# Expert stage of a two-block model on one core: the first head's gelus moved one query head up, buffers of the second head matched to the order in which they come free, one quarter of the last head moved to TensorE

## The chip, the cores and the metric

The kernel runs on one core of a Trainium2 chip. The metric is the time of one execution on the device in microseconds (us), as the median of three runs. One further execution was recorded by the hardware profiler; the rows below come from it.

## The reference

256 tokens of width 1024 go through two transformer-like blocks. All of the first block (gated linear attention, a grouped state-space layer, a feed-forward part) and the mixing and cross-attention parts of the second lie before the change. The change is in the last part, a product-key expert layer (PEER), in float32:

```python
def peer_ffn(xn, w_pq, sub_keys1, sub_keys2, expert_down, expert_up):
    def block(xb):                                   # 128 tokens
        qh = (xb @ w_pq).reshape(T, P_HEADS, 2, P_KEY_DIM)
        s1 = einsum('thd,nd->thn', qh[:, :, 0], sub_keys1)
        s2 = einsum('thd,nd->thn', qh[:, :, 1], sub_keys2)
        v1, i1 = top_k(s1, 16);  v2, i2 = top_k(s2, 16)
        ...                                          # best 16 of the 256 sums, their expert numbers
        g = softmax(top_s)
        u = expert_down[eidx]                        # (128, 8 heads, 16, 1024)
        a = gelu(einsum('thkd,td->thk', u, xb))
        return einsum('thk,thkd->td', g * a, expert_up[eidx])
```

So each of 256 tokens has 8 heads with 16 experts of 16,384, and each expert is one row of `expert_down` and one of `expert_up`, 1024 numbers each. After it come the residual addition and a last RMS norm.

## The kernel before

The program is written engine by engine, with semaphores between the engines; each engine runs its list in order.

**Groups and rows.** The expert stage works in 16 groups `g = 0..15`: block of 128 tokens `t = g // 8`, head `h = g % 8`. A group has 16 rows `i` (the 16 experts of each token). For a row, GpSimd issues one indirect DMA (`gathers_pool`, L1623) that brings, for each of the 128 tokens, its expert's `expert_down` and `expert_up` row side by side into one pair buffer, 128 x 2048 numbers (`GPAIR[b]`). There are 16 pair buffers. Nine of them (`SOON`) are free when the stage begins; the other seven lie on tensors that the query heads still use (three slots of `feat`, four of the weight ring) and come free when TensorE has computed the last scores (semaphore `s_ps`, value 9).

**What happens to a row.** VectorE multiplies the first half with the tokens and sums (`down_dve`, L1636, "a dot"). ScalarE applies gelu to the dots of one step (L1527), VectorE forms the coefficients (`coef_dve`, L1646), and the second half is added to the output with its coefficient. That is done either on VectorE (`up_dve`, L1670, "an update", into one of two accumulators ACC and ACB in turn), or on TensorE (`weigh`, L1460) for the rows called turned: ScalarE builds a diagonal matrix from the coefficient (L1535, slot `SLOT[i]` of `DIAG`) and TensorE multiplies the row with it into PSUM, four matmuls for a row. When a row has been used, its buffer may be filled again (`used(g, i)`, semaphores `s_usev` and `s_uset`).

**Steps.** A group runs in four steps of four rows (`STEPS`): dots of the step, one of four parts of the routing (top-k) of group g + 2, coefficients, updates. Nine of the 16 rows of a group are turned. Group 0 has other steps (`STEPS0`): only its last has turned rows. The last group (`STEPS1`) splits its last four rows into two steps of two that use VectorE and only ACC; `both` adds ACB to ACC ahead of them, and `close(1)` (L1687) adds what TensorE has summed in PSUM, between the dots and the coefficients of its step 3.

**Order around group 0.** While VectorE starts with group 0, TensorE still computes queries and scores of heads 1 to 7 (L886, L1442), and ScalarE copies them out (L1046, L1504), one head after the other. ScalarE's work for group 0 (exp of the gates, gelu of step q) is placed by hand behind the score copies of heads 3, 5, 6 and 7.

**Order of the buffers.** In group 0, row i goes into soon-buffer `i % 9`; in later groups row i goes into buffer i, and buffers 0 to 8 are the soon ones. Group 1's gather i waits for the last row of group 0 in that buffer, so 0 to 6 wait for rows 9 to 15, 7 and 8 for rows 7 and 8, and 9 to 15 for the last scores; GpSimd issues them in the order of i.

**Weights.** The query weights come in eight chunks of 1 MB on SP's queue, four buffers deep, the last ones while the first gathers run.

## Time and profile before

| | |
|---|---|
| median of three runs | 1691.73 us (1690.54 to 1692.25) |
| the profiled execution | 1693.7 us, span of its records 1692.0 us |
| busy: TensorE / VectorE / ScalarE / GpSimd | 1334.1 / 972.2 / 332.6 / 494.9 us |
| DMA: moved, mean | 389.75 MB, 230 GB/s over the span |
| gathers (GpSimd's DMA queue) | 270.16 MB |
| chain that ended last | PE 52%, DMA 24%, DVE 15% |

How to read the rows: times are us from the start of the span unless marked ns. PE is TensorE's matmul part, PEld its weight load, DVE is VectorE, ACT ScalarE, POOL GpSimd, SP SyncE. L1636 is line 1636 of the kernel. A row of a timeline gives the start, the duration, engine, line, operation, output and input, and in brackets how long the engine had been idle and what released it. Successive instructions of VectorE overlap by some hundredths of a microsecond, so the step from one start to the next is what an instruction costs. PEclk is the granted clock of TensorE as a share of 2.4 GHz. DMA share is the mean busy share of the 16 DMA engines; it can come out at 1.01.

### The profile page before, as it was taken

What the parts mean: (1) busy time and instruction counts of PE and PEld (TensorE: products, weight loads), DVE (VectorE), ACT (ScalarE), POOL (GpSimd) and SP (SyncE); (2) the same over time, 40 slices, a digit from 0 to 9 for tenths busy, and PEclk for the clock granted to TensorE, in tenths of its full rate; (3) what the DMA queues carried; (4) which work ended last, traced back from release to release, by engine and by line L of the source; (5) the groups of instructions that cost most, each with busy time, mean ns of one, the idle gap of its engine ahead of it and who ended that gap; (6) DMA issues with size and microseconds to landing.
All of it is one profiled execution on the core that took longest, in us unless ns stands there. A gap on an engine that the chain in (4) does not pass through costs nothing.

```text
span 1692.0 us, 14526 instructions
## 1 busy us (share of the span) xinstructions
PE 1334.1 (79%) x5214; PEld 943.3 (56%) x5214; DVE 972.2 (57%) x1844; ACT 332.6 (20%) x658; POOL 494.9 (29%) x389
## 2 busy tenths in 40 slices
PE   7999999999699999999598988566556555556654
PEld 5665678888588888888477877322222222222211
DVE  7799973121300010310631246988889899889877
ACT  2444321411100000111411211111111121112111
POOL 2477650000000000000000013575555555545550
PEclk9999999999899999999789989877777878777787
DMA  6221232244244434242123238899999999999995
GB/s 231 75 83 68 75 124 101 100 175 149 75 150 149 174 136 159 104 151 103 46 75 103 90 121 364 337 422 422 421 421 422 422 421 422 422 421 421 421 422 219
DMA packets 55918, 389.75 MB, mean 230 GB/s; under 512 B 6336, under 2 KB 7680, under 8 KB 9136
## 3 DMA queue, kind: packets, MB, share of 16 engines
q0 software_dynamic: 37216, 270.16, 38.6%
q1 hardware_dynamic: 16560, 115.48, 19.2%
q10 hardware_dynamic: 2080, 3.31, 0.5%
q8 instruction: 36, 0.59, 0.1%
q14 instruction: 26, 0.21, 0.0%
HBM read 387.88 MB, written 1.05 MB: 230 GB/s over the span
## 4 chain that ended last, share of the span: by engine, by line
PE 52%; DMA 24%; DVE 15%; POOL 4%; issue 3%; ACT 2%; ACTq 0%; DVEq 0%
PE psD L886 16%; DMA feat<-in_expert,arena 12%; DMA ring<-in_expert,arena 11%; PE psD L932 7%; PE psD L341 7%; PE psD L837 5%; PE psD L902 3%; PE psD L1034 2%; POOL feat L1623 2%; PE psN L294 2%; POOL ring L1623 1%; DVE feat L1670 1%; DVE arena L575 1%; DVE feat L493 1%; PE psD L830 1%
## 5 line engine op out<-in xcount | busy, mean ns | idle before, releaser
L886 PE MATMUL psD<-feat,ring 128*128 128x256 f32 (+1 forms) x1248 | 278.5, 385 | 13.2 <-DVE feat L328 6.0
L886 PEld LDWEIGHTS psD<-feat,ring 128*128 128x128 f32 x1248 | 239.3, 193 | 49.6 <-issue 13.0
L1623 POOL DMA_INDIRECT arena<-in_expert,arena x102 | 138.2, 1355 | 215.6 <-DVE arena L1603 56.2
L1835 POOL DMA_DIRECT2D arena<-in_sub x1 | 0.6, 591 | 603.3 <-ACT feat L1345 603.3
L837 PE MATMUL psD<-feat,ring 128*128 128x256 f32 (+1 forms) x576 | 138.2, 396 | 3.0 <-ACT feat L872 3.0
L1636 DVE CUSTOM_DVE_ANT_0 arena<-arena,feat 128x1024 f32<-128x1024 f32 x102 | 120.8, 1221 | 11.4 <-DMA arena<-in_expert,arena 11.3
L837 PEld LDWEIGHTS psD<-feat,ring 128*128 128x128 f32 x576 | 109.2, 194 | 30.7 <-issue 10.6
L1460 PE MATMUL psB<-arena 128*128 128x512 f32 x96 | 71.0, 897 | 69.4 <-ACT arena L1535 69.4
L1623 POOL DMA_INDIRECT feat<-in_expert,arena x77 | 111.1, 1442 | 49.1 <-issue 14.9
L932 PE MATMUL psD<-feat,ring 128*128 128x256 f32 x512 | 110.9, 379 | 1.1 <-ACT feat L943 1.1
L341 PE MATMUL psD<-feat,ring 128*128 128x256 f32 x512 | 110.8, 379 | 0.0
L1636 DVE CUSTOM_DVE_ANT_0 feat<-feat 128x1024 f32<-128x1024 f32 x77 | 93.0, 1223 | 30.0 <-DMA feat<-in_expert,arena 30.0
L932 PEld LDWEIGHTS psD<-feat,ring 128*128 128x128 f32 x512 | 97.2, 190 | 14.7 <-issue 1.5
L341 PEld LDWEIGHTS psD<-feat,ring 128*128 128x128 f32 x512 | 97.3, 190 | 13.2
L1623 POOL DMA_INDIRECT ring<-in_expert,arena x60 | 78.9, 1314 | 68.2 <-DVE feat L1670 23.1
L1460 PE MATMUL psY<-arena 128*128 128x512 f32 x44 | 39.0, 986 | 66.5 <-ACT arena L1535 66.5
L1527 ACT ACTIVATE arena<-arena 128x4 f32<-128x4 f32 (+1 forms) x65 | 13.3, 205 | 391.0 <-DVE arena L1636 391.0
L1460 PEld LDWEIGHTS psB<-arena 128*128 128x128 f32 x96 | 25.2, 281 | 108.8 <-ACT arena L1535 75.6
L1636 DVE CUSTOM_DVE_ANT_0 ring<-ring,feat 128x1024 f32<-128x1024 f32 x60 | 71.3, 1222 | 16.9 <-DMA ring<-in_expert,arena 16.9
L1460 PE MATMUL psB<-ring,arena 128*128 128x512 f32 x56 | 40.1, 881 | 46.7 <-ACT arena L1535 46.7
L1535 ACT ACTIVATE arena<-ident,arena 128x128 f32<-128x128 f32 x135 | 46.0, 393 | 116.6 <-DVE arena L1646 116.6
L1982 DVE TENSOR_TENSOR feat<-feat x16 | 11.1, 692 | 98.6 <-ACT feat L891 98.6
(489 smaller groups left out, 2207.6 us busy)
## 6 DMA issues: line engine op xcount, KB each, us to landing
ring<-in_w SPq DMA_DIRECT2D x108, 1024.0 KB, 4.8
arena<-in_expert,arena POOLq DMA_INDIRECT x102
feat<-in_expert,arena POOLq DMA_INDIRECT x77, 28.7
feat<-in_xT SPq DMA_DIRECT2D x2, 544.0 KB, 4.3
arena<-in_w_akv POOLq DMA_DIRECT2D x1, 1024.0 KB, 5.8
feat<-in_memT ACTq DMA_DIRECT2D x1, 1024.0 KB, 7.5
out<-feat SPq DMA_DIRECT2D x4, 256.0 KB
ring<-in_expert,arena POOLq DMA_INDIRECT x60, 27.9
```

What stands on the lines that cost most here:

```text
L294: mm = nc.tensor.matmul(psN[:, 0:T], ones[:, :], SQ[:, k, 0:T], start=(k == 0), stop=(k == KT - 1))
L341: mm = nc.tensor.matmul(psD[:, 2 * (j % 2) + m, 0:T], ring[:, j, k, m * P:(m + 1) * P], x[:, k], start=(k == 0), stop=(k == KT - 1))
L493: link(nc.vector.scalar_tensor_tensor(out=TURN, in0=TURN, scalar=MAGIC, in1=PROD, op0=ALU.subtract, op1=ALU.subtract))
L837: mm = nc.tensor.matmul(psD[:, m, 0:x.shape[2]], ring[:, slot, k, m * P:(m + 1) * P], x[:, k], start=(k == 0), stop=(k == KT - 1))
L886: mm = nc.tensor.matmul(psD[:, 2 * (c % 2) + m, 0:T], ring[:, j % RING, k, m * P:(m + 1) * P], x[:, k], start=(k == 0), stop=(k == KT - 1))
L902: mm = nc.tensor.matmul(psD[:, 2 * (c % 2) + m, 0:T2], ring[:, c % RING, k, m * P:(m + 1) * P], YSB[:, k], start=(k == 0), stop=(k == KT - 1))
L932: mm = nc.tensor.matmul(psD[:, 2 * half + m, 0:T], ring[:, kg, k, m * P:(m + 1) * P], x[:, KT * kg + k], start=(kg == 0 and k == 0), stop= ...
L1034: mm = nc.tensor.matmul(psD[:, 2 * (c % 2) + g, 0:CW], x[:, k, g * P:(g + 1) * P], ring[:, c % RING, k, :], start=(k == 0), stop=(k == KT ...
L1460: mm = nc.tensor.matmul(sums[t][half][:, 0:512], DIAG[:, SLOT[i]], row, start=first, stop=True, skip_group_check=True)
L1535: nc.scalar.activation(DIAG[:, k], ident[:, :], ACT.Identity, scale=COEF[:, t, c:c + 1]).then_inc(s_diag, 1)
L1623: (nc.gpsimd.indirect_dma_start(GPAIR[b], None, a["expert"], bass.IndirectOffsetOnAxis(ap=EID[:, t, c:c + 1], axis=0)) .then_inc(s_gb[b], 16))
L1636: (nc.vector.tensor_tensor_reduce(row, row, XTOK[:, t], 1.0, 0.0, ALU.mult, ALU.add, AD[:, t, c:c + 1]) .then_inc(s_usev, 1))
```

## The change

- ScalarE's work for the four steps of group 0 stands behind the score copies of heads 2, 4, 5 and 7 in place of 3, 5, 6 and 7.
- `SOON` becomes a list: it names, for each of the nine soon-buffers, the row that has it from group 1 on. Rows 0 to 8 of group 0 go into the buffers of rows 2, 3, 4, 12, 13, 14, 15, 0 and 1, and rows 9 to 15 into the first seven of them again. So group 1's gathers 0 to 4 wait for rows 7 to 11 of group 0, its gathers 5 to 11 for the last scores, and its gathers 12 to 15 for rows 12 to 15. What each gather waits for is now taken from a table of each buffer's last user.
- In the last group, all four rows of the third step (8 to 11) are turned; rows 8 and 10 get two diagonal slots of their own. `both` moves from behind the third step's updates to behind the second's.

```diff
--- before.py
+++ after.py
@@ -53,10 +53,10 @@
 
 STEPS = [([0, 1, 2, 3], [1, 3]), ([4, 5, 6, 7], [5, 6, 7]), ([8, 9, 10, 11], [9, 11]), ([12, 13, 14, 15], [13, 15])]
 STEPS0 = [(rows, []) for rows, _ in STEPS[:3]] + STEPS[3:]
-STEPS1 = STEPS[:3] + [([12, 13], []), ([14, 15], [])]
-SLOT = {i: k for k, i in enumerate(i for _, turned in STEPS for i in turned)}
-NT = len(SLOT)
-SOON = 9
+STEPS1 = STEPS[:2] + [([8, 9, 10, 11], [8, 9, 10, 11]), ([12, 13], []), ([14, 15], [])]
+NT = sum(len(turned) for _, turned in STEPS)
+SLOT = {i: k for k, i in enumerate([i for _, turned in STEPS for i in turned] + [8, 10])}
+SOON = [2, 3, 4, 12, 13, 14, 15, 0, 1]
 
 MQK_SCALE = MQK ** -0.5
 MAGIC = 1.5 * 2.0 ** 23
@@ -1005,16 +1005,16 @@
     GT = carve([2, PH, PTOP])
     GM = carve([2 * PH])
     AD = carve([2, PH * PTOP])
-    DIAG = carve([NT, P])
+    DIAG = carve([len(SLOT), P])
     COEF = carve([2, PH * PTOP])
     ACB = VT[:, 2]
     GFIN = rmask[:, 0:D]
     FS = carve([2, 4])
 
     slot = lambda v: v.rearrange("p k t -> p (k t)")[:, 0:2 * D]
-    GPAIR = [carve([2 * D]) for _ in range(6)] + [VT[:, 0:2].rearrange("p a d -> p (a d)"), slot(SQ), slot(ZS)]
-    assert len(GPAIR) == SOON
-    GPAIR += [slot(feat[:, i]) for i in (1, 3, 4)] + [slot(ring[:, j]) for j in range(RING)]
+    soon = [carve([2 * D]) for _ in range(6)] + [VT[:, 0:2].rearrange("p a d -> p (a d)"), slot(SQ), slot(ZS)]
+    late = [slot(feat[:, i]) for i in (1, 3, 4)] + [slot(ring[:, j]) for j in range(RING)]
+    GPAIR = [soon[SOON.index(i)] if i in SOON else late.pop(0) for i in range(PTOP)]
     assert len(GPAIR) == PTOP
 
     (s_mem, s_kv, s_c2, s_if, s_ifl, s_conv, s_silu, s_mrow, s_acol, s_acs, s_rb, s_em, s_dt, s_de, s_ms2, s_pt,
@@ -1377,13 +1377,14 @@
             NCOEF[_g, _q] = len(NCOEF) + 1
 
     def pair(g, i):
-        return i % SOON if g == 0 else i
+
+        return SOON[i % len(SOON)] if g == 0 else i
 
     def filled_pair(g, i):
 
         if g == 0:
-            return i // SOON + 1
-        return g + sum(j % SOON == i for j in range(PTOP))
+            return i // len(SOON) + 1
+        return g + sum(pair(0, j) == i for j in range(PTOP))
 
     def used(g, i):
 
@@ -1503,8 +1504,8 @@
             nc.scalar.wait_ge(s_ps, h + 2)
             (nc.scalar.activation(SCO[:, :, 2 * h:2 * h + 2], psB[:, h % 2].rearrange("p (t x n) -> p t x n", t=2, x=2),
                                   ACT.Identity).then_inc(s_psc, 1))
-            if h in (3, 5, 6, 7):
-                coefficients(0, (3, 5, 6, 7).index(h))
+            if h in (2, 4, 5, 7):
+                coefficients(0, (2, 4, 5, 7).index(h))
         for g in range(1, 2 * PH):
             for q in range(len(steps(g))):
                 coefficients(g, q)
@@ -1606,19 +1607,17 @@
     def gathers_pool():
 
 
+        last = {}
         for g in range(2 * PH):
             t, h = g // PH, g % PH
             nc.gpsimd.wait_ge(s_eid, g + 1)
             for i in range(PTOP):
                 b = pair(g, i)
-                if g == 0 and i >= SOON:
-                    nc.gpsimd.wait_ge(*used(0, i - SOON))
-                if g == 1 and i < SOON:
-                    nc.gpsimd.wait_ge(*used(0, i + SOON if i + SOON < PTOP else i))
-                if g == 1 and i == SOON:
+                if b in last:
+                    nc.gpsimd.wait_ge(*used(*last[b]))
+                elif g:
                     nc.gpsimd.wait_ge(s_ps, PH + 1)
-                if g > 1:
-                    nc.gpsimd.wait_ge(*used(g - 1, i))
+                last[b] = g, i
                 c = h * PTOP + i
                 (nc.gpsimd.indirect_dma_start(GPAIR[b], None, a["expert"],
                                               bass.IndirectOffsetOnAxis(ap=EID[:, t, c:c + 1], axis=0))
@@ -1716,7 +1715,7 @@
                     close(0)
                 if g == PH and q == 1:
                     scale(0)
-                if g == PH - 1 and q == 3 or g == 2 * PH - 1 and q == 2:
+                if g == PH - 1 and q == 3 or g == 2 * PH - 1 and q == 1:
                     both(g, q)
         scale(1)
```

## Rows read from the trace of the kernel before

**Rows 1.** The page's second part, the span in 40 equal slices: DMA share, tenths.

```profile
DMA  6221232244244434242123238899999999999995
```

**Rows 2.** Windows: busy us (count) per engine, then PEclk, DMA share, GB/s.

```profile
1010.00:1051.00 41.00, 34.79 (x167) 29.60 (x167) 26.11 (x79) 8.55 (x15) 13.86 (x12) 0.96 0.99 406
1051.00:1079.00 28.00, 19.35 (x82) 14.79 (x81) 27.57 (x43) 6.37 (x12) 11.67 (x7) 0.84 0.63 232
1079.00:1669.00 590.00, 342.78 (x560) 135.93 (x558) 519.86 (x1091) 100.81 (x250) 319.90 (x236) 0.78 1.01 421
1669.00:1678.00 9.00, 4.25 (x10) 1.44 (x8) 8.59 (x12) 1.10 (x4) 0.00 (x0) 0.97 0.16 65
...
1051.00:1055.00 4.00, 4.00 (x20) 3.54 (x19) 3.88 (x5) 0.00 (x0) 1.80 (x2) 1.00 0.02 10
```

**Rows 3.** VectorE's waits, 1080 us to the end: total, times, longest.

```profile
DVE feat L1636 <- DMA feat<-in_expert,arena: 30.0, 35, 1.3
```

**Rows 4.** Timeline of GpSimd: start, duration, operation, idle before and its releaser.

```profile
1043.00 1.99 POOL L1623 DMA_INDIRECT arena<-in_expert,arena  x1 [0.30 <-issue]
1052.89 1.75 POOL L1623 DMA_INDIRECT arena<-in_expert,arena  x1 [7.91 <-DVE feat L1670]
...
1065.80 1.24 POOL L1623 DMA_INDIRECT arena<-in_expert,arena  x1 [7.63 <-DVE VT L1670]
...
1075.99 1.75 POOL L1623 DMA_INDIRECT arena<-in_expert,arena  x1 [4.32 <-DVE feat L1670]
1079.00 1.01 POOL L1623 DMA_INDIRECT arena<-in_expert,arena  x1 [1.26 <-PE psN L1460]
```

**Rows 5.** Timeline of ScalarE, first query heads.

```profile
1022.15 0.60 ACT L1504 ACTIVATE feat<-psB 128x512 f32<-128x512 f32 x1 [1.31 <-PE psB L1442]
...
1032.65 0.60 ACT L1504 ACTIVATE feat<-psB 128x512 f32<-128x512 f32 x1 [1.31 <-PE psB L1442]
...
1036.17 0.20 ACT L1527 ACTIVATE arena<-arena 128x4 f32<-128x4 f32 x1
...
1041.47 0.60 ACT L1504 ACTIVATE feat<-psB 128x512 f32<-128x512 f32 x1 [1.31 <-PE psB L1442]
...
1050.78 0.20 ACT L1527 ACTIVATE arena<-arena 128x4 f32<-128x4 f32 x1
```

**Rows 6.** Timeline of VectorE, groups 0 and 1.

```profile
1024.21 1.23 DVE L1636 CUSTOM_DVE_ANT_0 arena<-arena,feat 128x1024 f32<-128x1024 f32 x1 [1.12 <-DMA arena<-in_expert,arena]
...
1027.91 0.29 DVE L1566 FIND_INDEX8 arena<-arena,feat 128x8 uint32<-128x128 f32 x1
...
1056.13 1.22 DVE L1636 CUSTOM_DVE_ANT_0 feat<-feat 128x1024 f32<-128x1024 f32 x1
...
1062.29 0.22 DVE L1646 SCALAR_TENSOR_TENSOR arena<-arena 128x4 f32<-128x4 f32 x1
...
1067.34 1.22 DVE L1636 CUSTOM_DVE_ANT_0 arena<-arena,feat 128x1024 f32<-128x1024 f32 x1
...
1082.34 1.23 DVE L1636 CUSTOM_DVE_ANT_0 arena<-arena,feat 128x1024 f32<-128x1024 f32 x1 [1.99 <-DMA arena<-in_expert,arena]
...
1093.25 1.22 DVE L1636 CUSTOM_DVE_ANT_0 feat<-feat 128x1024 f32<-128x1024 f32 x1 [0.53 <-DMA feat<-in_expert,arena]
```

**Rows 7.** One line of the code, L1623, 1017.5 to 1018 us.

```profile
DMA to landing us min/median/max: 17.5/19.0/20.6
```

**Rows 8.** Timeline of TensorE, scores of the last query head.

```profile
1066.76 1.13 PE L1442 MATMUL psB<-arena,feat 128*128 128x128 f32 x8 [0.78 <-ACT feat L1046]
```

**Rows 9.** Timeline of VectorE, end of the kernel.

```profile
1668.85 1.23 DVE L1636 CUSTOM_DVE_ANT_0 feat<-feat 128x1024 f32<-128x1024 f32 x1 [1.26 <-DMA feat<-in_expert,arena]
...
1676.69 1.28 DVE L1687 TENSOR_TENSOR feat<-feat,psB 128x512 f32<-128x512 f32 x2
```

**Rows 10.** Matmuls of the weighing, L1460, in two windows: ns min/median/max, first and last start.

```profile
L1460 PE MATMUL psB<-arena x4: 1057/1057/1219, 1661.1 to 1663.8; 128*128 128x512 f32 x4
...
L1460 PE MATMUL psB<-feat,arena x8: 592/592/697, 1671.1 to 1674.2; 128*128 128x512 f32 x8
```

## Prediction

> **What bounds the kernel now.** I read the page's slices first: from the slice that begins near 1100 us nearly every tenth of the DMA row is a 9 [rows 1]. So the expert stage is a transfer stage. The windows make that exact: from 1079 to 1669 us the 16 DMA engines stand at a share of 1.01 and move 421 GB/s, while GpSimd issues 236 gathers [rows 2]. One gather is 128 x 2048 x 4 bytes = 1.049 MB, which is 2.49 us at 421 GB/s, and 590 / 236 is 2.50 us. VectorE is the next candidate: 519.9 of these 590 us (88%) [rows 2]. But it waits for gathers to land, 35 times for one kind of buffer alone, 30.0 us in all [rows 3]. DMA sets this stretch.
>
> Inside that stretch no reordering can win anything. What is left is where DMA is not busy: before 1079 us, and after the last gather has landed. From 1010 to 1051 us DMA is full as well (406 GB/s, share 0.99), because the last query weights load beside the first gathers. From 1051 to 1079 us it moves only 232 GB/s, and from 1051 to 1055 us next to nothing on any engine (10 GB/s) [rows 2]. The loss is 28 x (1 - 232/421) = 12.6 us. GpSimd's timeline names the cause: it waits 7.91, 7.63 and 4.32 us for VectorE's updates before it may refill a buffer [rows 4]. The updates are late because their gelu is: it sits on ScalarE behind the scores of query heads 3 and 5 (score copies at 1032.65 and 1050.29, gelus at 1036.17 and 1050.78) [rows 5].
>
> **Head, gelus and buffers.** No operation is added to group 0; only places change. I walk through the new order with durations of before.
>
> Step 0. The fourth dot starts at 1024.21 and group 2's first routing part ends at 1028.20 (1027.91 + 0.29) [rows 6]. The gelu now follows head 2's score copy (1022.15). Before, it came 3.52 us after such a copy (1032.65 to 1036.17) [rows 5]: 1025.7 us, so it hides under the routing and the updates start near 1028.5 in place of 1036.9. The second and later gathers into used buffers (numbers 9 to 12) go out from about 1030 in place of 1038. This alone gives DMA nothing: it is full until 1051 anyway. It moves VectorE forward.
>
> Step 1. Of gathers 6 and 7 the second lands 20.6 us after its issue at 1017.88, at 1038.5 [rows 7], so dot 7 ends near 1039.7 and the dots no longer hold the gelu. It now follows head 4's copy (1041.47) at 1041.96 (0.49 behind, as 1050.78 behind 1050.29), 8.8 us earlier. GpSimd refilled 2.11 us after this gelu (1050.78 to 1052.89) [rows 4, 5]: gather 13 goes at 1044.1, seven us before DMA runs dry. The updates end 5.35 us behind the gelu (1050.78 to 1056.13) [rows 5, 6], at 1047.3.
>
> Step 2. Four dots and the routing part take 6.16 us (1056.13 to 1062.29), coefficient and four updates 5.05 us (1062.29 to 1067.34) [rows 6]. So coefficients come at 1053.5 and updates end at 1058.5. The gelu stands behind head 5's copy (ends 1050.9), earlier than the dots (1051.9): no wait. Under the new mapping group 1 takes its buffers as they come free: its gather 0 needs update 7 (1047.3), gathers 1 to 4 need updates 8 to 11 (1055.8 to 1058.5). Even at the longest issue here, 1.99 + 0.30 us [rows 4], the fourth goes out by 1062.7. Gathers 5 to 11 need only TensorE's last scores, whose wait is at 1067.9 (1066.76 + 1.13) [rows 8]. They used to stand behind gathers 3 to 8, of which the third needed step 3's first update. SP's last weight loads wait on TensorE alone, whose heads don't move, and they are issued while DMA is full in both versions.
>
> DMA then: dry at 1051 before, now eight gathers follow (13, 14, 15 and group 1's 0 to 4), to 1051 + 8 x 2.49 = 1070.9. Group 1's gather 5 goes out at 1068.2. A lone gather took 6.35 us from issue to the dot that waited for it (1075.99 to 1082.34) [rows 4, 6]: 1074.5, against 1073.4 by the queue. I take the later: gather 7 lands at 1074.5 + 2 x 2.49 = 1079.5. Before, VectorE waited for that same gather until 1093.25 [rows 6]. The gain is 13.7 us by this chain, and 12.6 by the bytes. The difference is that a gather counts as landed when the slowest of 16 engines has done its share. After 1669 us the traffic sinks to 65 GB/s but goes on to 1678 [rows 2], so such an engine exists. I take 13.1.
>
> The Trainium skill ("DMA: Bandwidth & Descriptors", Latency and other measured facts) says that DMA engines 7 and 15 are usually slower than the others in traces. The trailing 65 GB/s agrees with a few engines behind; by that alone the sum would use 13.7.
>
> **Does the gain reach the end?** VectorE must follow. Before, it began group 1's fourth dot at 1082.34. Now step 3's dots start at 1058.5 and end at 1063.1, its routing part at 1065.3, and gelu and coefficients wait for head 7's score copy (1067.9 + 0.6) to 1068.9. Two own updates end at 1071.6, and the fourth dot of group 1 starts at 1075.0. That is 7.3 us earlier, not 13.7, so VectorE lags DMA by some 6 us more. Its work is 0.88 x 39.8 = 35 us in a group for which DMA takes 39.8, so it catches up 4 to 5 us per group, done in two groups of the fourteen left. Cover for the lag is the queue of issued gathers. Cost 0.
>
> **Tail, third quarter on TensorE.** Removed from VectorE after the last group's third quarter: two updates (2.4 us). Moved ahead of it: the addition of the two accumulators, 1.2 us, now before dot 8. The next dots wait for their gathers anyway (10 and 11 land 2.49 us apart, the last at 1668.85) [rows 9], so this costs 0. Added to ScalarE: two diagonals, 0.35 us each, hidden behind TensorE. Added to TensorE: two rows of four matmuls. The closing additions wait for all of them. Before, they started at 1676.69 with no wait named [rows 9]. TensorE's eight matmuls start from 1671.1 to 1674.2 and take 0.592 us each, so 0.443 apart, at granted clock 0.97 in that stretch [rows 2, 10]. Sixteen end at 1671.1 + 15 x 0.443 + 0.59 = 1678.3. VectorE, with dots 12 and 13 done by about 1675, waits for that. What follows (last coefficients, four updates, two dots, norm, output) keeps its length. So the tail becomes 1678.35 - 1676.69 = 1.7 us longer: the 3.6 us saved on VectorE turn into a longer wait for TensorE. Bounds: -1.6 if TensorE's rows were free (gather 13 lands at 1668.85 + 2 x 2.49 = 1673.8, its dot ends at 1675.0, the additions start at 1675.1), +8.9 at the low clock, where the spacing is (1663.8 - 1661.1) / 3 = 0.90 us [rows 10] and sixteen take 14.5 us.
>
> **Sum.** -13.1 + 1.7 = -11.4 us. The profiled execution, 1693.7 us with a span of 1692.0, would become 1682.3. It stands 2.0 above the median of the runs, 1691.73, which becomes 1680.3.
>
> **Rivals.**
> A. VectorE sets the pace after the head. For: 88% busy, and it gains only 7.3 us. Against: its waits on DMA [rows 3]. Time: 1691.7 - 7.3 + 1.7 = 1686.1.
> B. TensorE falls to the low clock in the last rows. For: it was there at 1661 to 1664, in the same group [rows 10]. Against: the rows that end just before keep it high, and the new work has no gap. In full: 1680.3 + 7.2 = 1687.5; half of it, 1683.9.
> C. GpSimd cannot issue fast enough while VectorE is busy. Issue lengths from 1.0 to 1.99 us in one timeline show that something lengthens them; at 2.29 us each, idle included, they still stay below 2.49. Should each of the eleven gathers 5 to 15 take twice the 1 us lengthening more, 3.3 us, DMA loses 11 x 0.8 = 9 us: 1689.3, no measurable change. The Trainium skill ("SBUF — State Buffer", SBUF: two separate sides) warns that VectorE in a two-port mode locks GpSimd out of writing descriptors, and that DMA then sits idle; it would make this rival, and the 1.0 against 1.99 us agrees with its direction.
> D. The other side, slower: ScalarE, in order, is held in step 2's gelu by dot 11 and can't copy query head 6 (wanted at 1057.2), so every later score and group 1's gather 5 slip. It begins 5.2 us after dot 11's forecast end. Each us beyond costs one; the gain is gone at 5.2 + 11.4 = 16.6 us, slower by over 0.2% at 20. For: the gelu now stands ahead of the queries. Against: the dot's gather is issued 8 us earlier than before.
> E. The change doesn't reach DMA: the first gelu still waits for table loads or dots, and only the new mapping acts. Gathers 5 to 11 of group 1 then start at 1068.2 in place of 1082.8, but behind gathers 1 to 4, which need step 2 at its old time (from 1063.7). The hole at 1051 stays, 4 us, the rest closes mostly: 1684.
>
> **How the numbers follow.** Forecast (1678 to 1682.5) 0.66, A 0.09, B 0.06, E 0.07, C 0.04, D 0.04, more gain than forecast 0.04. 0.2% is 3.4 us, about what a measurement of this kernel can tell from no change. Faster are all but C and D: 0.92. C is the same, 0.04; D slower, 0.04. The range begins at 1676.5 (tail free, 13.7 gained: 1691.7 - 13.7 - 1.6 = 1676.4) and ends at 1687 (A, E and most of B within). Outside stay C, D and the end of B, about 1 in 10; small slips of the forecast's own case fall inside.
>
> **What would show it.** Right: DMA share near 1 from 1010 us without a hole; gelus near 1026 and 1042; GpSimd waiting at most until 1068.2 for TensorE's scores; the fourth dot of group 1 near 1075, its gather no longer awaited; VectorE's waits on DMA back by group 3; in the tail an idle of 3 us before the closing additions, put down to TensorE. Wrong: a hole before 1070; the sixteen matmuls at 1.06 us each; query heads later than before; or a DMA share below 1 in groups 1 to 3 (A).

## The result, and the profile after

The changed kernel takes 1686.02 us (median of 7 executions, 1682.0 to 1687.66) against 1690.54 us for the kernel before (median of 7, 1686.86 to 1692.25). The ratio is 0.9972 with a 95% interval of 0.9959 to 0.9985: about 4.7 us faster, 2.5 to 6.9 by the interval. The forecast was 11.4 us. The sign held and the median lies within the range, but less than half of the gain came.

The profiled execution of the changed kernel took 1687.66 us (span 1685.9); that of the kernel before took 1693.7 (span 1692.0). I cut both spans at the same four events: the stage's first gather, VectorE's dot of the last group's row 11, the start of the closing additions, the end.

| stretch, us | before | after | forecast of the difference |
|---|---|---|---|
| start to the first gather | 1008.88 | 1011.56 | 0 |
| first gather to dot of row 11 | 659.97 | 646.79 | -13.1 |
| dot of row 11 to closing additions | 7.84 | 12.31 | +1.7 |
| closing additions to the end | 15.31 | 15.24 | 0 |
| sum (span) | 1692.0 | 1685.9 | -11.4 |

Against this one execution the head's term looks exact. But nothing in the first stretch was changed, and it differs by 2.7 us; and the third grew by 4.5 in place of 1.7. Whether 13.1 is the gain of an ordinary execution is a separate question, which the experiments answer with no.

**DMA** in the changed kernel (columns as in [rows 2]; the windows are those, the last one ends earlier):

```profile
1010.00:1051.00 41.00, 36.03 (x177) 30.86 (x176) 32.83 (x88) 9.52 (x17) 16.78 (x16) 0.96 0.96 388
1051.00:1055.00 4.00, 4.00 (x24) 3.59 (x23) 4.00 (x7) 0.60 (x1) 3.69 (x2) 1.00 1.02 424
1051.00:1079.00 28.00, 22.21 (x111) 17.65 (x109) 26.38 (x53) 7.06 (x14) 18.23 (x12) 1.00 1.01 421
1079.00:1660.00 581.00, 342.95 (x540) 134.57 (x540) 517.22 (x1079) 100.82 (x250) 312.47 (x230) 0.77 1.01 421
```

The stretch that moved 232 GB/s before [rows 2] moves 421, and the hole from 1051 to 1055 us is gone.

**GpSimd**, timeline of the changed kernel, its waits in group 0 and 1 (compare [rows 4]):

```profile
1034.64 1.21 POOL L1622 DMA_INDIRECT arena<-in_expert,arena  x1 [11.89 <-DVE feat L1667]
...
1047.43 1.75 POOL L1622 DMA_INDIRECT arena<-in_expert,arena  x1 [6.81 <-DVE feat L1669]
...
1058.64 1.74 POOL L1622 DMA_INDIRECT feat<-in_expert,arena  x1 [3.64 <-DVE feat L1669]
...
1069.58 0.94 POOL L1622 DMA_INDIRECT feat<-in_expert,arena  x1 [3.38 <-PE psB L1443]
```

The first is gather 9, then 13, then group 1's gather 1, then its gather 5. The last one waits for TensorE's scores of the last head, 58.0 us after the first gather (1011.56); forecast were 59.3 (1068.2 - 1008.9).

**ScalarE, VectorE and TensorE**, timelines of the changed kernel, query heads 2 to 4 and the steps of group 0 (compare [rows 5], [rows 6], [rows 8]):

```profile
1021.74 0.60 ACT L1505 ACTIVATE feat<-psB 128x512 f32<-128x512 f32 x1 [1.31 <-PE psB L1443]
...
1030.41 0.20 ACT L1528 ACTIVATE arena<-arena 128x4 f32<-128x4 f32 x1 [5.16 <-DVE arena L1635]
1030.52 0.58 ACT L1046 ACTIVATE feat<-psD 128x512 f32<-128x512 f32 x1
...
1043.82 0.20 ACT L1528 ACTIVATE arena<-arena 128x4 f32<-128x4 f32 x1 [0.32 <-DVE arena L1635]
```

```profile
1029.14 1.22 DVE L1635 CUSTOM_DVE_ANT_0 arena<-arena,feat 128x1024 f32<-128x1024 f32 x1 [3.39 <-DMA arena<-in_expert,arena]
...
1033.61 0.75 DVE L1667 TENSOR_SCALAR feat<-arena 128x1024 f32<-128x1024 f32 x1
...
1061.87 1.22 DVE L1635 CUSTOM_DVE_ANT_0 arena<-arena,feat 128x1024 f32<-128x1024 f32 x1
...
1076.21 1.21 DVE L1635 CUSTOM_DVE_ANT_0 arena<-arena,feat 128x1024 f32<-128x1024 f32 x1
```

```profile
1031.24 1.71 PE L1443 MATMUL psB<-arena,feat 128*128 128x128 f32 x8 [2.63 <-ACT feat L1046]
1032.75 8.20 PE L886 MATMUL psD<-feat,ring 128*128 128x256 f32 x32
...
1068.18 1.13 PE L1443 MATMUL psB<-arena,feat 128*128 128x128 f32 x8 [0.78 <-ACT feat L1046]
```

Step 0 did not go as forecast. The gelu's table load ends by 1025.2 us (1023.96 + 1.28), but dot 3 waits 3.39 us for its gather and starts at 1029.14, so the gelu comes at 1030.41. ScalarE works in order: head 3's copy stands behind that gelu and starts at 1030.52, its matmuls having ended at 1028.6. TensorE is idle for 2.63 us, and head 4's matmuls take 8.20 us. This is rival D's mechanism, at step 0 where I had not looked for it. It cost DMA nothing here, which stood at a share of 1.01 from 1051 us on.

**The tail**, VectorE and then TensorE in the changed kernel (compare [rows 9], [rows 10]):

```profile
1658.35 1.23 DVE L1635 CUSTOM_DVE_ANT_0 ring<-ring,feat 128x1024 f32<-128x1024 f32 x1 [1.20 <-DMA ring<-in_expert,arena]
...
1670.66 1.28 DVE L1686 TENSOR_TENSOR feat<-feat,psB 128x512 f32<-128x512 f32 x2 [6.15 <-PE psB L1461]
```

```profile
1649.65 6.98 PE L1461 MATMUL psB<-feat,arena 128*128 128x512 f32 x12 [3.03 <-ACT arena L1536]
1660.57 10.06 PE L1461 MATMUL psB<-ring,arena 128*128 128x512 f32 x16 [3.93 <-ACT arena L1536]
```

The closing additions waited 6.15 us for TensorE. (A float32 matmul of the program stands in the trace as two records. The counts of eight, twelve and sixteen here, as in the prediction, are records: four for each row.) The sixteen matmuls took 10.06 us, where 7.2 were forecast; TensorE had been idle for 3.93 us ahead of them, and the granted clock from 1660 to 1669 us was 0.64.

### The profile page after: what moved, and what is told of

Same layout as the page of the kernel before. It is cut to its first block, busy times and chain, and to the rows that moved or that the text cites. A ratio compares the mean times of both kernels' runs of the same rounds, so it can differ in the third digit from the quotient of the medians.

```text
span 1685.9 us, 14542 instructions
## 1 busy us (share of the span) xinstructions
PE 1344.0 (80%) x5222; PEld 948.1 (56%) x5222; DVE 968.7 (57%) x1842; ACT 332.9 (20%) x660; POOL 495.9 (29%) x389
## 4 chain that ended last, share of the span: by engine, by line
PE 53%; DMA 24%; DVE 16%; POOL 3%; ACT 2%; issue 2%; ACTq 0%; DVEq 0%
PE psD L886 15%; DMA ring<-in_expert,arena 13%; DMA VT<-in_expert,arena 10%; PE psD L932 7%; PE psD L341 7%; PE psD L837 5%; PE psD L902 3%; PE psD L1034 2%; PE psN L294 2%; POOL ring L1622 2%; PE psB L1461 1%; DVE ring L1635 1%; DVE feat L1669 1%; DVE arena L575 1%; DVE feat L493 1%
## 5 line engine op out<-in xcount | busy, mean ns | idle before, releaser
L886 PE MATMUL psD<-feat,ring 128*128 128x256 f32 (+1 forms) x1248 | 279.2, 386 | 13.2 <-DVE feat L328 6.0
L1622 POOL DMA_INDIRECT arena<-in_expert,arena x102 | 142.8, 1400 | 174.2 <-DVE arena L1604 56.2
L1461 PE MATMUL psB<-feat,arena 128*128 128x512 f32 x128 | 83.4, 811 | 64.6 <-ACT arena L1536 64.6
L1622 POOL DMA_INDIRECT feat<-in_expert,arena x77 | 92.4, 1200 | 108.2 <-DVE feat L1669 31.6
L1622 POOL DMA_INDIRECT ring<-in_expert,arena x60 | 92.4, 1540 | 47.1 <-DVE feat L1669 15.3
L341 PEld LDWEIGHTS psD<-feat,ring 128*128 128x128 f32 x512 | 97.3, 190 | 13.2
L1461 PEld LDWEIGHTS psB<-feat,arena 128*128 128x128 f32 x128 | 31.0, 255 | 113.0 <-ACT arena L1536 71.6
L1461 PE MATMUL psY<-feat,arena 128*128 128x512 f32 x56 | 43.1, 862 | 54.0 <-ACT arena L1536 54.0
L1461 PE MATMUL psB<-arena 128*128 128x512 f32 x60 | 45.5, 901 | 44.6 <-ACT arena L1536 44.6
```

Of the source, the lines that this page charges most:

```text
L341: mm = nc.tensor.matmul(psD[:, 2 * (j % 2) + m, 0:T], ring[:, j, k, m * P:(m + 1) * P], x[:, k], start=(k == 0), stop=(k == KT - 1))
L886: mm = nc.tensor.matmul(psD[:, 2 * (c % 2) + m, 0:T], ring[:, j % RING, k, m * P:(m + 1) * P], x[:, k], start=(k == 0), stop=(k == KT - 1))
L1461: mm = nc.tensor.matmul(sums[t][half][:, 0:512], DIAG[:, SLOT[i]], row, start=first, stop=True, skip_group_check=True)
L1622: (nc.gpsimd.indirect_dma_start(GPAIR[b], None, a["expert"], bass.IndirectOffsetOnAxis(ap=EID[:, t, c:c + 1], axis=0)) .then_inc(s_gb[b], 16))
```

## The experiments

All are timed against the kernel before, run on the same chip as the variant; the chips differ from round to round. The early part of the kernel (first stretch) lay between 1006.1 and 1011.6 us in eighteen profiles, whatever the kernel, so single times scatter by about 5 us. I therefore give three things for each: the ratio, and from its one profile the second stretch (first gather to dot of row 11) and the third (to the closing additions).

| kernel | ratio, 95% interval | median us | second | third | matmuls of the last step that has any |
|---|---|---|---|---|---|
| before, again | 1.0001, 0.9993 to 1.001 | 1689.62 | 655.01 | 7.84 | 8 in 5.40 us |
| before, third | 1.0003, 0.9993 to 1.0013 | 1689.69 | 655.90 | 7.84 | 8 in 5.40 |
| changed, again | 0.9972, 0.9961 to 0.9983 | 1685.58 | 646.28 | 10.87 | 16 in 8.62 |
| changed, third | 0.9970, 0.9962 to 0.9979 | 1684.72 | 646.32 | 10.85 | 16 in 8.60 |
| head only | 0.9934, 0.9920 to 0.9948 | 1678.07 | 646.88 | 7.83 | 8 in 3.70 |
| head again | 0.9942, 0.9927 to 0.9957 | 1679.77 | 647.90 | 7.84 | 8 in 5.40 |
| tail only | 1.0020, 1.0009 to 1.0031 | 1693.40 | 654.86 | 11.09 | 16 in 8.83 |
| gelus only | 0.9987, 0.9977 to 0.9997 | 1687.24 | 653.11 | 7.84 | 8 in 3.70 |
| buffers only | 0.9959, 0.9946 to 0.9972 | 1682.04 | 648.82 | 7.84 | 8 in 5.40 |
| before with a made stall | 1.0014, 1.0003 to 1.0025 | 1690.67 | 658.55 | 7.84 | 8 in 5.40 |
| head with a made stall | 0.9940, 0.9927 to 0.9953 | 1679.45 | 646.47 | 7.84 | 8 in 5.40 |
| warm tail | 0.9959, 0.9943 to 0.9975 | 1682.13 | 646.64 | 9.39 | 16 in 7.13 |
| accumulators joined early | 0.9945, 0.9933 to 0.9957 | 1680.04 | 646.42 | 7.35 | 8 in 5.08 |
| the same, closed late | 0.9949, 0.9936 to 0.9962 | 1681.54 | 646.23 | 11.99 | 8 in 5.21 |
| changed, closed late | 0.9932, 0.9919 to 0.9945 | 1679.06 | 646.86 | 12.29 | 16 in 10.03 |
| changed, closed late, again | 0.9947, 0.9933 to 0.9961 | 1680.59 | 646.79 | 12.33 | 16 in 10.07 |

Theory 1 at the start: the head gains 13 us in every execution, and the tail gives back most of it. Theory 2: the head gains less in ordinary executions, the tail costs 1.7. Theory 3: the tail costs the 4.5 us of the profile.

**Head only**: the changed kernel without its tail (the two places that matter; the two extra diagonal slots go too).

```diff
-STEPS1 = STEPS[:2] + [([8, 9, 10, 11], [8, 9, 10, 11]), ([12, 13], []), ([14, 15], [])]
+STEPS1 = STEPS[:3] + [([12, 13], []), ([14, 15], [])]
-                if g == PH - 1 and q == 3 or g == 2 * PH - 1 and q == 1:
+                if g == PH - 1 and q == 3 or g == 2 * PH - 1 and q == 2:
```

> The changed kernel with its tail undone: the last group's third step again has rows 9 and 11 on TensorE and 8 and 10 on VectorE. Theory 1 (the head gains about 13 us in every execution, the tail gives most of it back because TensorE's sixteen last matmuls run at the low clock in many executions): 12 to 14 us faster than before, near 1677.5. Theory 2 (the head gains less in ordinary executions than in the profiled one, the tail costs only the 1.7 us of the prediction): 5 to 7 us faster, near 1684. Theory 3 (the tail costs the 4.5 us that the profile of the changed kernel shows): about 9 us faster, near 1681.5.

Measured: 11.2 us faster (8.8 to 13.5), between the theories. The tail is that of before: 7.83 us to additions that wait for nobody (VectorE's timeline).

```profile
1655.59 1.23 DVE L1635 CUSTOM_DVE_ANT_0 ring<-ring,feat 128x1024 f32<-128x1024 f32 x1 [1.25 <-DMA ring<-in_expert,arena]
...
1663.42 1.28 DVE L1686 TENSOR_TENSOR feat<-feat,psB 128x512 f32<-128x512 f32 x2
```

**Tail only**, the reverse edit on the kernel before.

> The kernel before with only the tail changed (rows 8 to 11 of the last group on TensorE, accumulators joined a step earlier). Theory 1: 6 to 9 us slower than before. Theory 2: 1 to 2 us slower. Theory 3: 4 to 5 us slower. In the profile the sixteen matmuls take between 7.2 us (high clock) and 14.5 us (low clock), and VectorE waits for them ahead of L1687.

Measured: 3.4 us slower (1.5 to 5.2), third stretch 11.09, 3.25 longer. Theory 1's 6 to 9 us is out. Its second stretch, 654.86 us, brought the surprise: the head of the kernel before, unchanged, 5.1 us shorter than in the first profile.

**The changed kernel again.**

> The changed kernel once more, for a second profile and more times. All theories: ratio near 0.997, 4 to 6 us faster. Theory 1: the duration of the last sixteen matmuls differs from the 10.06 us of the first profile. Theory 2: the gathers' landing against the start of the stage is earlier than before by clearly less than 13 us.

Measured: 5 us faster than before, sixteen matmuls in 8.62 us, second stretch 646.28. That is what every changed head gives, so the part that varied was before's.

**What the first profile of before had of its own.** TensorE's timeline in that execution, heads 2 and 3:

```profile
1010.04 7.07 PE L886 MATMUL psD<-feat,ring 128*128 128x256 f32 x32
1020.98 1.13 PE L1442 MATMUL psB<-arena,feat 128*128 128x128 f32 x8 [3.87 <-issue]
1021.95 8.76 PE L886 MATMUL psD<-feat,ring 128*128 128x256 f32 x32
```

Head 2's matmuls end at 1017.11, but its scores start at 1020.98, and 3.87 us of idle go to no engine that the profile shows. Head 3's take 8.76 us. Two other engines wait for the same matmuls, ScalarE for its copy and SP for its next weight load, and both go on only 3.1 to 3.3 us after their end:

```profile
1020.24 0.60 ACT L1046 ACTIVATE feat<-psD 128x512 f32<-128x512 f32 x1 [9.40 <-remote]
...
1020.38 0.33 SPq L1770 DMA_DIRECT2D ring<-in_w  x1
```

In the third profile ScalarE follows 0.04 us and SP 0.18 us behind them (1018.59 and 1018.73 against 1018.55). So what came late in the first was what TensorE's head 2 signals, and not ScalarE alone; why, the trace does not show. In the third profile of before TensorE does heads 2 and 3 in the usual step of 8.8 us:

```profile
1011.48 7.07 PE L886 MATMUL psD<-feat,ring 128*128 128x256 f32 x32
1019.33 1.13 PE L1442 MATMUL psB<-arena,feat 128*128 128x128 f32 x8 [0.78 <-ACT feat L1046]
1020.30 7.07 PE L886 MATMUL psD<-feat,ring 128*128 128x256 f32 x32
```

> The kernel before once more, for a second profile of it. Theory H (before's head depends on when TensorE finishes its query heads, the changed one's doesn't: in the first profile TensorE lost 5 us at heads 2 and 3, so that execution overstates the gain): if TensorE's heads follow each other every 8.8 us here, from the stage's first gather to the dot of the last group's row 11 it takes about 655 us; if TensorE stalls again, up to 660. Theory 2 (first profile typical): 660 us whatever TensorE does. Ratio 1 by all.

> The kernel before, third profile. If TensorE's stall at query head 2 is rare: 655 us from the first gather to the dot of row 11, and query heads 8.8 us apart. If it is common: 658 to 660. Ratio 1.

Measured: 655.01 and 655.90 us, heads 8.8 us apart in both. With tail only that makes three profiles of the old head at 655 to 656 and one at 660. The stretch from 1051 to 1079 us moved 300 GB/s in the second profile, not 232 [rows 2]. By the prediction's own reckoning that is 28 x (1 - 300/421) = 8.0 us lost, not 12.6 (9.1 in the third profile, at 284 GB/s):

```profile
1051.00:1079.00 28.00, 15.55 (x69) 11.28 (x68) 25.45 (x56) 5.97 (x12) 13.29 (x10) 0.85 0.77 300
```

**A made stall.** Four matmuls (eight records) ahead of head 2's scores, in the kernel before and in the one with only the changed head.

```diff
             nc.tensor.wait_ge(s_dev, FIRST["pq"] + h + 1)
+            if h == 2:
+                for _ in range(4):
+                    nc.tensor.matmul(psD[:, 2, 0:512], ident[:, :], GFIN[:, 0:512], start=True, stop=True)
```

> The kernel before with four more matmuls of 512 columns (3.5 us at the high clock, into a bank of PSUM that is free then) on TensorE ahead of query head 2's scores, as a made stall like that of the first profile. Theory H (before's head pays every microsecond that TensorE is late): first gather to the dot of the last group's row 11 grows from 655 to 658.5 us, the kernel is 3 to 4 us slower than before. Rival (the first profile's 660 came from elsewhere, DMA itself for instance): stays at 655, same time.

> The same four matmuls in the kernel that has the changed head and the tail of before. Theory H (the changed head hides such a stall, because head 3's copy on ScalarE is held by the gelu of step 0 anyway and DMA still has gathers): the stretch stays at 646.6 to 647.5 us, 0 to 1 us slower than head_only (1678 to 1679.5). Rival (the new head pays it as well): 650 us, 3.5 us slower.

TensorE's timelines, before and then the changed head:

```profile
1016.42 3.67 PE L1442 MATMUL psD<-rmask,ident 128*128 128x512 f32 x8 [0.78 <-ACT feat L1046]
...
1063.93 1.13 PE L1445 MATMUL psB<-arena,feat 128*128 128x128 f32 x8 [0.78 <-ACT feat L1046]
```

```profile
1016.80 3.67 PE L1443 MATMUL psD<-rmask,ident 128*128 128x512 f32 x8 [0.78 <-ACT feat L1046]
...
1029.05 1.13 PE L1446 MATMUL psB<-arena,feat 128*128 128x128 f32 x8 [0.78 <-ACT feat L1046]
...
1064.32 1.13 PE L1446 MATMUL psB<-arena,feat 128*128 128x128 f32 x8 [0.78 <-ACT feat L1046]
```

Measured: 658.55 us in the kernel before, 3.3 above the mean of the three undisturbed profiles, and 646.47 in the changed head, nothing more. The times show the first less clearly: 1690.67 against 1689.62 to 1689.69 for the plain kernel (ratio 1.0014, so 0.5 to 4.2 us slower by its interval, where 3 to 4 were expected), and 1679.45 against 1678.07 and 1679.77. In the profiles the time by which TensorE is late goes into the old head in full, since its gelus stand behind the copies of heads 3 and 5: its last scores start 56.53 us after the first gather with the made stall and 57.88 in the first profile, against 53.1 undisturbed, which is 3.4 and 4.8 us late for 3.3 and 4.7 us more. The new head absorbs a stall of this size at head 2: ScalarE holds head 3's copy for the gelu anyway, and now TensorE is not idle meanwhile, so the last scores end at about the same distance from the first gather (57.7 us, against 57.75). So the 13.2 us between the first two profiles are, to 0.1, 8.6 (655.3, the mean of three, to 646.7, the mean of eleven with the changed head) and 4.7 of that execution's own stall.

**Gelus only, buffers only**: each half of the head on the kernel before.

> The kernel before with only the gelus moved one query head up. Theory H: the hole in DMA between groups' steps 0 and 1 closes, but group 1's gather 3 still waits for the first update of step 3, so a hole of 5 to 7 us remains; 3 to 5 us faster than before. If the gelus alone did all of it: 8 to 12 us faster. If they do nothing without the buffers: 0.

> The kernel before with only the new assignment of the pair buffers. Theory H: a hole of 3 to 4 us remains where group 0's gather 13 waits for the gelu of step 1, what follows closes for the most part: 4 to 7 us faster than before. If the buffers alone did all of it: 8 to 12 us faster.

GpSimd's waits, first with the gelus alone, then with the buffers alone:

```profile
1046.48 1.75 POOL L1623 DMA_INDIRECT arena<-in_expert,arena  x1 [6.67 <-DVE feat L1670]
...
1059.39 1.24 POOL L1623 DMA_INDIRECT arena<-in_expert,arena  x1 [7.63 <-DVE VT L1670]
...
1071.06 1.75 POOL L1623 DMA_INDIRECT arena<-in_expert,arena  x1 [5.80 <-DVE feat L1670]
```

```profile
1045.67 1.74 POOL L1622 DMA_INDIRECT arena<-in_expert,arena  x1 [7.91 <-DVE feat L1669]
...
1056.87 1.75 POOL L1622 DMA_INDIRECT feat<-in_expert,arena  x1 [3.64 <-DVE feat L1669]
```

Measured: 1.9 us gained by the gelus (653.11 against 655.0; times 2.2 us), 6.2 by the buffers (648.82; times 6.9), 8.4 by both. With the gelus alone gather 13 goes out 35.87 us after the first gather (39.24 before), but group 1's gathers 1 and 3 still wait 7.63 and 5.80 us for single updates. The buffers do three quarters of the work. Of the 3 to 4 us that I expected to stay at gather 13, 2.1 were left (648.82 against 646.7).

**Warm tail.** Three matmuls (six records) into a bank that nobody reads, between the last group's second and third step, on the changed kernel.

```diff
-            for _, turned in steps(fixed):
+            for q, (_, turned) in enumerate(steps(fixed)):
+                if fixed == 2 * PH - 1 and q == 2:
+                    for _ in range(3):
+                        nc.tensor.matmul(psD[:, 0, 0:512], ident[:, :], GFIN[:, 0:512], start=True, stop=True)
```

> The changed kernel with three more matmuls of 512 columns (identity times g_final, into a PSUM bank that nobody reads) on TensorE between the last group's second and third step, to fill the idle stretch of 3.9 us in which the granted clock fell. Theory 1 and 3: the sixteen matmuls run at the high clock from their start, about 7.2 us, and the kernel is 3 to 7 us faster than the changed one (1679 to 1683). Theory 2: no difference from the changed kernel.

```profile
1646.47 7.08 PE L1464 MATMUL psB<-feat,arena 128*128 128x512 f32 x12 [4.64 <-ACT arena L1539]
1653.38 2.74 PE L1459 MATMUL psD<-rmask,ident 128*128 128x512 f32 x6
1657.39 7.13 PE L1464 MATMUL psB<-ring,arena 128*128 128x512 f32 x16 [1.26 <-ACT arena L1539]
```

Measured: idle ahead of the sixteen matmuls 1.26 us in place of 3.93, the sixteen in 7.13 us, third stretch 9.39: 1.55 us longer than before's, the forecast's 1.7. In times 3.5 us faster than the changed kernel by the medians; by the third stretch, 1.5 to 2.9. What separates 1.7 from 3.0 to 4.5 is the granted clock, and filling the idle stretch ahead kept it up. Why the sixteen take 8.6 us in some profiles and 10.06 in others, behind the same 3.8 to 4.0 us of idle, no run here settles.

**Joined early, closed late.** The first keeps rows 8 and 10 on VectorE, both into one accumulator, and joins the accumulators a step earlier. The second moves the closing additions behind the updates of rows 12 and 13 and the last two dots too. The third does only that, on the changed kernel:

```diff
             dve.wait_ge(s_uset, max(n for (g, _), n in NTURN.items() if g // PH == t))
+            if t:
+                dve.wait_ge(s_usev, NUP[2 * PH - 1, 13])
...
-                if g == 2 * PH - 1 and q == 3:
+                if g == 2 * PH - 1 and q == 4:
                     close(1)
```

> The changed head with another tail: rows 8 and 10 of the last group stay on VectorE but both go to one accumulator, so the two accumulators are joined a step earlier, under the wait for gathers; TensorE gets nothing more. Theory 1: about 1.1 us faster than head_only (1677), the addition of 1.25 us gone and 0.1 lost to the chain of two updates; in the profile 6.7 us from the dot of row 11 to the closing additions in place of 7.8. If joining early is not hidden: the same as head_only.

> close_early with the closing additions one step further down, behind the last two dots. TensorE's sum then has 5 us more to be ready, and the waits for the last gathers are filled with updates. Theory 1 (what the tail costs is VectorE waiting for TensorE and for gathers 12 and 13): no wait ahead of the closing additions, from the dot of row 11 to the end of the span 21.5 us in place of 23.1 in the kernel before; 1.5 us faster than head_only, near 1677. If the order of the additions doesn't matter: as close_early, 22.6.

> The changed kernel (all four rows of the third step on TensorE) with the closing additions one step further down. Theory 1: the cost of the third quarter on TensorE was only that VectorE waited for it; with 5 us more cover the wait is 0 to 1 us, from the dot of row 11 to the end of the span 21 to 22 us in place of 26.1 to 27.6; 1677 to 1679, 6 to 8 us faster than the changed kernel. If TensorE's matmuls cost VectorE something else: slower than close_late by more than 1 us.

VectorE and TensorE of the changed kernel closed late:

```profile
1656.63 1.23 DVE L1635 CUSTOM_DVE_ANT_0 ring<-ring,feat 128x1024 f32<-128x1024 f32 x1 [1.20 <-DMA ring<-in_expert,arena]
...
1668.92 1.29 DVE L1688 TENSOR_TENSOR feat<-feat,psB 128x512 f32<-128x512 f32 x2 [0.70 <-PE psB L1461]
```

```profile
1658.85 10.03 PE L1461 MATMUL psB<-ring,arena 128*128 128x512 f32 x16 [3.96 <-ACT arena L1536]
```

Measured: the late additions wait only 0.70 us although the sixteen matmuls take 10.03 us, as long as in the slowest profiles. From the dot of row 11 to the end of the span: 27.55, 26.1 and 26.1 us in the changed kernel's three profiles, 23.15 before, 22.6 joined early, 21.8 joined early and closed late, 22.2 changed and closed late. Joined early, the additions came 7.35 us after that dot, 0.68 of it a wait for TensorE; 6.7 were expected. In times the four best tails can't be told apart: 1678.07 to 1681.54, intervals overlapping. The two variants that join early were expected near 1677 and missed it, at 1680.04 and 1681.54; neither was faster than head only.

**Repeats.**

> The changed head with the tail of before, once more. If the early part's noise explains why it was 11 us and not 8.4 faster: the profile shows 646 to 647 us from the stage's first gather to the dot of row 11 and 7.84 from there to the closing additions, and the median lies between 1678 and 1681. If the head really gains 11: median at 1678 again with the same early part as the kernel before.

> The changed kernel, third profile. From the dot of row 11 to the closing additions 10.5 to 12.5 us (sixteen matmuls in 8 to 10 us, partly at the low clock), time 4 to 5 us behind head_again. If the low clock lasts through all sixteen in ordinary executions: up to 16 us there, time 7 us behind.

> after_late once more (changed kernel, closing additions one step further down). 1677 to 1681, ratio 0.993 to 0.994; from the dot of row 11 to the end of the span 21.5 to 22.5 us.

Measured: head again 1679.77 (9.8 us faster), the changed kernel 1684.72, so 5 us between them, and 1680.59 with the late closing. Over all executions the changed kernel has a mean of 1684.9 (29), head only 1679.3 (11), changed and closed late 1679.6 (12), and the kernel before, as timed beside them, 1689.5 (87). So the kernels that are 10 us faster than before are the changed head with the tail of before and the changed head with the changed tail closed late. The tail as changed costs 3.4 us in times on the kernel before and 5.6 on the changed head (1684.9 - 1679.3); the profiles say 3.0 to 4.5.

## Why the prediction was right and wrong

**What bounds the kernel: right.** DMA stood at a share of 0.96 from 1010 to 1051 us and of 1.01 after it, and the second stretch shrank by what the hole had cost: 8.6 us, where the second and third profiles of before lost 8.0 and 9.1 us of transfer from 1051 to 1079 us. VectorE did not take over (rival A).

**Head, the term of -13.1: mis-sized.** The hole closed in each profile of the changed head, and against its own execution the number came out (-13.18). That says nothing of other executions: the hole was measured in one, in which TensorE lost nearly 5 us at heads 2 and 3. The ordinary gain is 8.6 us by the profiles. The profile showed both signs: the execution lay above the median, which I noted and then scaled away with a difference, and TensorE's rows had an idle of 3.87 us with no releaser, between heads that otherwise follow each other every 8.8 us. A difference worked out from a profile keeps the accident if the accident lies in the part that the change removes.

**Step 0: wrong, without cost.** Forecast were updates near 1028.5; they began at 1033.61 (2.7 us of it from the later start of the stage). Dot 3's gather landed 13.7 us after its issue (1015.41 to 1029.14), against 11.5 in the profile of before that I had (1012.73 to 1024.21), and ScalarE, held by the gelu, kept TensorE waiting. The 11.5 belongs to that execution too. In the third profile of before, issued at 1014.17, it was 14.0, and the updates began 23.28 us after the first gather, where the first profile has 28.05 (1036.93 against 1008.88):

```profile
1028.17 1.23 DVE L1636 CUSTOM_DVE_ANT_0 arena<-arena,feat 128x1024 f32<-128x1024 f32 x1 [3.43 <-DMA arena<-in_expert,arena]
...
1033.60 0.75 DVE L1668 TENSOR_SCALAR feat<-arena 128x1024 f32<-128x1024 f32 x1
```

In the changed kernel's three profiles they begin 22.05 to 22.8 us after it. So the first gelu's move, priced at 8.4 us of earlier updates, brings 0.5 to 1.2 us against an undisturbed execution. It has a price as well: the prediction says of TensorE's query heads that they "don't move", but the last scores start 56.6 to 57.2 us after the first gather, against 53.1 in the undisturbed kernel before. That GpSimd's wait for them ended near its forecast (58.0 us against 59.3) is luck, a coincidence of two delays: the accident in the one execution and the held copy in the other. DMA did not feel it: joined early, the last scores start at 53.9 us and the second stretch is 646.42, within the 646.2 to 647.9 of the nine profiles of the changed head whose last scores start at 56.6 to 57.2. I put rival D at step 2 and excused step 0. Steps 1 and 2 were right: gelu of step 1 32.3 us after the first gather (forecast 33.1), updates of step 2 done at 50.3 (49.6), group 1's fourth dot at 64.7 (66.1).

**Closing the hole: right.** No hole before 1079 us, and GpSimd's last long wait is the one for the last scores.

**Tail, +1.7: mis-sized.** The wait for TensorE was there, in kind as forecast (6.15 us of idle). The sixteen matmuls took 8.6 to 10.1 us, not 7.2: I took the clock of the eight matmuls of before [rows 10] for sixteen that start after a longer idle. In the first profile of before only 1.5 us of idle lay ahead of them, in the changed kernel 3.8 to 3.9. Those eight were not typical either. In the second and third profile 2.48 and 2.88 us of idle lie ahead, and the same eight take 5.40 us, not 3.70:

```profile
1663.37 5.40 PE L1460 MATMUL psB<-feat,arena 128*128 128x512 f32 x8 [2.48 <-ACT arena L1535]
```

Rival B was there in part, 1.3 to 2.8 of its 7.2 us, and I had given it 0.06 because "the new work has no gap"; the gap lies ahead of it. Measured in three profiles of the changed kernel: +4.5, +3.0, +3.0, and +3.25 with the tail alone.

The sum with both terms as measured: -8.6 + 3.5 = -5.1 us; the ratios of the changed kernel say -4.7 to -5.1.

**The rule of the Trainium skill on GpSimd's descriptors** ("SBUF — State Buffer", SBUF: two separate sides), rival C: issues again took up to 1.99 us, but DMA stayed at 421 GB/s in that stretch, so it cost nothing here; what lengthens the issues was not tested. The rule of the Trainium skill on slower DMA engines ("DMA: Bandwidth & Descriptors", Latency and other measured facts) bore only on 13.1 against 13.7; the stretch shrank by 13.18 against an execution with an accident in it, so the traces do not decide between them.

**Open.** What held TensorE for 3.87 us in the first profile; it did not come back in three further profiles of that head, and no record in the trace explains it. How often ordinary executions have it is not known. Head only gained 10.2 us by the means of its eleven times and 8.6 by the profiles; the scatter of the early part can account for the difference, but that was not shown. Why that early part varies by 5 us (4 of them within the first 36) was not tried.

## What to carry to other kernels

Before a hole in a profile is priced, look whether that execution's own mishap widened it: compare its time with the median, and look for idle time without a releaser on the engines that feed the hole. A number from such a profile can also look better confirmed than it is, when both versions are a little late for different reasons. Where a late engine can be hidden, the change also removes the cost of its mishaps; in the old head they added to the time one for one. Work moved to an engine that others must wait for wants its wait placed as late as the program allows: the same four rows on TensorE cost 3 to 4.5 us when the sum was read two dots and two updates early, and nothing that could be measured once it was read after them.

## What the runs showed of the hardware

- Sixteen matmuls of 128 x 512 float32 took 7.13 us behind 1.26 us of idle on TensorE, 8.83 us behind 2.85, and 8.6 to 10.1 us behind 3.8 to 4.0 us. The granted clock was 0.64 of 2.4 GHz, a mix of its two levels, in the nine microseconds of the 10.06 us case, and 0.81 in those of the 8.60 us case. Eight such matmuls took 3.70 us behind 1.5 to 1.8 us of idle and 5.1 to 5.4 us behind 2.3 to 3.8 us.
- In the first 36 us the same instructions came up to 4 us apart in different executions: the first matmul of L466 started between 32.43 and 36.45 us in the eighteen profiles. A kernel's time carries that scatter, so a change of 4 us needs many executions or a cut at events past that part.
- In one of the eighteen profiles ScalarE and SP, which both wait for TensorE's last matmul of a head, went on 3.1 and 3.3 us after its end, where it was 0.04 and 0.18 us in the third profile of before, and TensorE stood idle for 3.87 us; the trace shows no cause.
- A gather that was the fourth of nine issued 1.3 us apart reached the dot that waited for it 11.5 us after its issue in one profile of the kernel before and 14.0 us in another.
